# Pooling moved to VectorE, output chunks regrouped, and a ring of 14 weight slots

### What is the reference?

```python
def layer(x, kv_buf, pool_buf, gla_s0, pos0, ...):
    h = rmsnorm(x, norm1_g)
    proj = jnp.einsum('btd,de->bte', h, w_in)
    qa, ka, va, ub, qc, kc, vc, rc, ga = jnp.split(proj, points, axis=-1)
    ...
    out_a = ...                          # dilated window attention, (B, T, 768)
    u_ext = jnp.concatenate([pool_buf, ub], axis=1)
    out_b = pool_mix(u_ext, pos0, w_pool, pool_scale)   # trailing means over 2, 4, 8, 16 minus the token,
    ...                                                 # then a 128x128 map for each of the 4 groups
    out_c = ...                          # gated linear attention, per-head norm, gate, (B, T, 768)
    mix = jnp.concatenate([out_a, out_b, out_c], axis=-1)
    x = x + jnp.einsum('btm,md->btd', mix, w_o)
    h2 = rmsnorm(x, norm2_g)
    f = jax.nn.silu(jnp.einsum('btd,df->btf', h2, w_ffn_gate)) * jnp.einsum('btd,df->btf', h2, w_ffn_up)
    x = x + jnp.einsum('btf,fd->btd', f, w_ffn_down)
    return x, ka, va, new_pool, S_new
```

### What does the change do?

Five things are changed together. The pooling (sums, means, minus the token) runs on VectorE in the vc0 stage, its transposes and maps on TensorE after the second and third quarter of that stage. The order of loads and the slots of the 16 output chunks are new. The feed-forward's ring has 14 raw slots in place of 11 (two of them new, 21 and 22), behind three chunks that take the slots of the first three output chunks; the first three feed-forward chunks are split after output chunks 6, 8 and 10 in place of 9, 13 and 15. The last four output chunks are multiplied as one group, and two of the four turns of x1 go between them, the other two behind the first feed-forward chunk. The gain of the gated attention's norm is loaded once instead of four times over the heads, and earlier; the final norm's gain is loaded by SyncE behind the last chunk.

```diff
@@ -165,14 +165,18 @@
 IN_AT = (0, 4 * BW, 4 * BW + 4 * (CK + RANK))
 IN_W = (4 * BW, 4 * (CK + RANK), 4 * BW)
 RING = sum(IN_W)
-RAW_O = (20, 13, 5, 6, 10, 12, 7, 8, 14, 15, 4, 3, 16, 17, 18, 19)
-RAW_FF = (20, 5, 6, 11, 10, 12, 7, 8, 9, 4, 3)
+RAW_O = (20, 13, 5, 6, 10, 14, 15, 16, 17, 18, 19, 4, 12, 3, 7, 8)
+RAW_FF = (11, 6, 10, 9, 21, 22, 4, 20, 13, 5, 12, 3, 7, 8)
+
+SPLIT_AFTER = (6, 8, 10)
 def raw_slot(i):
     if i < N_IN:
         return (i + 2) % 3
-    return RAW_O[i - N_IN] if i < N_FFN0 else RAW_FF[(i - N_FFN0) % len(RAW_FF)]
+    if i < N_FFN0 + 3:
+        return RAW_O[i - N_IN] if i < N_FFN0 else RAW_O[i - N_FFN0]
+    return RAW_FF[(i - N_FFN0 - 3) % len(RAW_FF)]
 def split_slot(i):
@@ -252,7 +259,7 @@
             [late[:, 0:2048], tab[:, spent:spent + 2048], gen[:, 2048:4096], pool_mem[:, 0:2048], gen[:, gates_at:gates_at + 2048]]
         w_hi += [hi_ring[:, 0:2048], hi_ring[:, 2048:4096], hi_more]
         w_lo += [lo_ring[:, 0:2048], lo_ring[:, 2048:4096], lo_more]
-        raw += raw_more + [extra]
+        raw += raw_more + [extra, gen[:, 7888:9936], gen[:, 9936:11984]]
         psum = ctx.enter_context(nc.psum_tensor("psum", [P, 8, 512], F32))
         at = [0]
@@ -328,14 +334,11 @@
...
-        gf = area(D, base=4096)
-        h2 = area(KT, MINE)
-        sil = area(512)
-        f_tok = area(512)
-        squares = area(D)
-        yt = squares
-        final_squares = area(D, base=4096 + D)
-        h2_hi, h2_lo = h2_split[:, 0], h2_split[:, 1]
+        h2 = mix_whole
+        f_tok = area(512, base=4096 + KT * MINE)
+        sil = junk[:, 0:512]
+        squares = psum[0:MINE, 0:4, :].rearrange("p a b -> p (a b)")
+        gf, yt, final_squares = (raw[raw_slot(N_CHUNKS + n)] for n in range(3))
...
@@ -541,7 +544,7 @@
                 sp.wait_ge(wlo_done, split_done(N_IN - 1 if raw_slot(i) == 3 else N_IN - 2))
             elif raw_slot(i) in (5, 6, 7, 8):
                 sp.wait_ge(w_used, AT["rc1", 0 if raw_slot(i) < 7 else 1] + 1)
-            elif raw_slot(i) == 9:
+            elif raw_slot(i) in (9, 21, 22):
                 sp.wait_ge(st_out, 32)
                 sp.wait_ge(o_tr, 1)
@@ -582,7 +585,7 @@
                 if N_IN <= i < N_FFN0:
                     continue
-                b = before(split_slot, i) if i < N_IN else N_IN + (9, 13, 15)[i - N_FFN0] if i < N_FFN0 + 3 else i - 3
+                b = before(split_slot, i) if i < N_IN else N_IN + SPLIT_AFTER[i - N_FFN0] if i < N_FFN0 + 3 else i - 3
                 if b is not None:
                     act.wait_ge(w_used, b + 1)
                 for n in range(len(pieces(i))):
@@ -721,8 +724,11 @@
             for i in range(AT["vc0", 2], N_IN - 3):
                 load(sp, i)
-            for i in (N_IN + 1, N_IN - 3, N_IN - 2, *range(N_IN + 2, N_IN + 6), N_IN - 1, *range(N_IN + 6, N_CHUNKS)):
+            for i in (N_IN + 4, N_IN + 12, N_IN + 1, N_IN - 3, N_IN - 2, N_IN + 2, N_IN + 3, N_IN - 1, N_IN + 14, N_IN + 15,
+                      N_IN + 5, N_IN + 6, N_IN + 11, N_IN + 13, *range(N_IN + 7, N_IN + 11), *range(N_FFN0, N_CHUNKS)):
                 load(sp, i)
+            sp.wait_ge(wlo_done, split_done(before(raw_slot, N_CHUNKS)))
+            sp.dma_start(gf[0:MINE, :], bass.AP(gain_f.tensor, gain_f.offset, [[0, MINE], [1, D]])).then_inc(gf_in, 16)
             for n in range(2):
                 sp.wait_ge(y_done[n], n + 1)
                 sp.dma_start(y[:, 1024 * n:1024 * n + 1024], yt[0:MINE, 1024 * n:1024 * n + 1024]).then_inc(y_out, 16)
@@ -751,34 +757,10 @@
                 else:
                     pool.dma_start(cring[:, c % 2, :], cache_v[c - 2 * HA]).then_inc(c_in[c % 2], 16)
-            pool.wait_ge(consts_in, 16)
-            pool.wait_ge(pl_in, 32)
-            pool.wait_ge(u_ev, 3)
-            n = 0
...
-                pool.tensor_tensor(pooled[:, g, 0:OWN], pooled[:, g, 0:OWN], upx[:, g, PBUF:up_w], ALU.subtract).then_inc(pl_done, 1)
-                pool.tensor_tensor(pooled[:, g, OWN:MINE], pooled[:, g, OWN:MINE], ups[:, g, PBUF:us_w], ALU.subtract).then_inc(pl_done, 1)
-
+            pool.wait_ge(do_t, 1)
+            pool.dma_start(gn[0:MINE, :], bass.AP(gain_c.tensor, gain_c.offset, [[0, MINE], [1, DV]])).then_inc(gla_in, 16)
             pool.wait_ge(g_done, 3)
-            pool.wait_ge(pl_done, 2 * NPOOL)
...
@@ -788,12 +770,12 @@
             pool.wait_ge(qk_tr, 1)
             pool.dma_start(s0[0:DK, :], state_in).then_inc(gla_in, 16)
-            pool.dma_start(gn[0:MINE, :].rearrange("p (h v) -> p h v", h=HC),
-                           bass.AP(gain_c.tensor, gain_c.offset, [[0, MINE], [0, HC], [1, DV]])).then_inc(gla_in, 16)
             pool.wait_ge(gla_in, 32)
             pool.wait_ge(rc_sil, 1)
-            pool.tensor_tensor(rc[0:MINE, :], rc[0:MINE, :], gn[0:MINE, :], ALU.mult).then_inc(gr_done, 1)
+            for h in range(HC):
+                x = slice(DV * h, DV * h + DV)
+                pool.tensor_tensor(rc[0:MINE, x], rc[0:MINE, x], gn[0:MINE, :], ALU.mult).then_inc(gr_done, 1)
             pool.wait_ge(s_ev, 3 * HC)
             pool.dma_start(o_pg, S[2][0:DK, :]).then_inc(st_out, 16)
             pool.dma_start(o_sg, sn[0:DK, :]).then_inc(st_out, 16)
@@ -806,8 +788,6 @@
                 pool.tensor_tensor(h2_lo[:, 4 * q:4 * q + 4, :], h2[:, 4 * q:4 * q + 4, :], h2_hi[:, 4 * q:4 * q + 4, :].bitcast(F32),
                                    ALU.subtract).then_inc(h2l, 1)
-            pool.wait_ge(w_used, N_FFN0)
-            pool.dma_start(gf[0:MINE, :], bass.AP(gain_f.tensor, gain_f.offset, [[0, MINE], [1, D]])).then_inc(gf_in, 16)
             pool.wait_ge(gf_in, 16)
             for n in range(3):
@@ -1003,31 +983,47 @@
...
+            def u_turn():
+
+                pe.wait_ge(own_ev, 2)
+                pe.wait_ge(d_c, 6)
+                for g in range(NPOOL):
+                    mm = pe.transpose(psum[:, 5, MINE_U * g:MINE_U * g + MINE_U], u_tok[0:MINE_U, P * g:P * g + P],
+                                      ident[0:MINE_U, 0:MINE_U])
+                mm.then_inc(u_tr, 1)
+
+            def pool_maps():
+
+                pe.wait_ge(z_ev, 1)
+                pe.wait_ge(pl_done, 2 * NPOOL)
+                pe.wait_ge(pl_in, 32)
+                for g in range(NPOOL):
+                    mm = pe.matmul(psum[:, 5, MINE * g:MINE * g + MINE], wp[:, g, :], pooled[:, g, :], start=True, stop=True)
+                mm.then_inc(pl_mm, 1)
+
...
                 if t == 0:
                     pe.wait_ge(d_c, 6)
                     pe.wait_ge(ga_T, 2)
                     pe.wait_ge(wg_in, 32)
+                    pe.wait_ge(u_ev, 3)
+                if t == 2:
+                    pe.wait_ge(pl_sc, 1)
                 if t >= 2:
                     pe.wait_ge(z_ev, t - 1)
                 pe.matmul(psum[0:n, (5, 3)[t % 2], 0:CK], gaT[0:RANK + 1, GA_AT[t]:GA_AT[t] + n], wg2[0:RANK + 1, :],
                           start=True, stop=True).then_inc(z_mm, 1)
             by_tokens(pe, "vc0", 0, TILES, ALL, GLA_FREE(kc_ev, 3), {2: decode_turn, 4: gate_turn})
-            by_tokens(pe, "vc0", 1, TILES, ALL, None, values_of(0, 1, 2, 3))
+            by_tokens(pe, "vc0", 1, TILES, ALL, None, values_of(0, 1, 2, 3) | {4: u_turn})
             gates(0)
...
@@ -1045,14 +1041,6 @@
...
-            def pool_maps():
-
-                pe.wait_ge(pl_done, 2 * NPOOL)
-                pe.wait_ge(pl_in, 32)
-                for g in range(NPOOL):
-                    mm = pe.matmul(psum[:, 4, MINE * g:MINE * g + MINE], wp[:, g, :], pooled[:, g, :], start=True, stop=True)
-                mm.then_inc(pl_mm, 1)
-
...
@@ -1112,22 +1098,37 @@
             def o_chunks_back(*ks):
-                last = ks[-1] == KT - 1
+                for k in ks:
+                    pe.wait_ge(*arrived(N_IN + k, 0))
+                    row_quads(pe, N_IN + k, mix_whole[:, k, :], False, False)
+                for k in ks:
+                    row_pair(pe, N_IN + k, 0, mix_whole[:, k, :], False, False)
+                    row_pair(pe, N_IN + k, 1, mix_whole[:, k, :], False, False).then_inc(w_used, 1)
+
+            def h2_turn(q):
+                pe.wait_ge(x1_done, 4 + q + 1)
+                if q == 3:
+                    pe.wait_ge(n2, 1)
+                bank = (6, 7, 5, 6)[q]
+                for k in range(4):
+                    mm = pe.transpose(psum[:, bank, MINE * k:MINE * k + MINE], x1[0:MINE, 512 * q + P * k:512 * q + P * k + P], ident[0:MINE, 0:MINE])
+                mm.then_inc(h2_tr, 1)
+
+            def o_chunks_last(*ks):
+
                 for k in ks:
                     pe.wait_ge(*arrived(N_IN + k, 0))
                     mm = row_quads(pe, N_IN + k, mix_whole[:, k, :], False, k == KT - 1)
-                if last:
-                    mm.then_inc(o_bank, 1)
-                    for b in range(2):
-                        for k in ks:
-                            mm = row_pair(pe, N_IN + k, b, mix_whole[:, k, :], False, k == KT - 1)
-                        if b == 0:
```

(159 more changed lines are left out.)

17 lines of the change are left out of this document (removed).

### Where does the old version spend its time?

How to read it: one execution, slowest core, us unless ns; L and a number is a source line. 1 busy time by engine, 2 the same in 40 slices (tenths; PEclk the granted TensorE clock), 3 DMA queues, 4 the chain that set the end, 5 groups by cost and what they waited for, 6 DMA issues and landing times.

```text
span 829.3 us, 10219 instructions; the slowest of 8 cores (823.9 to 830.3 us)
## 1 busy us (share of the span) xinstructions
PE 799.4 (96%) x4400; PEld 561.7 (68%) x4400; DVE 480.4 (58%) x352; ACT 422.5 (51%) x367; POOL 49.0 (6%) x83
## 2 busy tenths in 40 slices
PE   5999999999999999999999999999999999999996
PEld 5999979877889778785325666666666555555553
DVE  4763352524333216222147888888888777787786
ACT  5822143414234207331128767777677666656665
POOL 0020000011000115300002000000000000000001
PEclk9999999999999999999998999999999999999998
DMA  8856245355523553979997999999999999999993
GB/s 263 281 161 203 93 177 226 140 186 166 188 92 93 170 167 127 325 266 328 277 319 241 334 345 347 342 329 341 343 348 333 335 340 349 334 340 338 345 344 111
DMA packets 34827, 215.32 MB, mean 260 GB/s; under 512 B 4989, under 2 KB 5038, under 8 KB 15694
## 3 DMA queue, kind: packets, MB, share of 16 engines
q1 hardware_dynamic: 32126, 203.67, 72.2%
q0 software_dynamic: 2368, 10.46, 4.3%
q10 hardware_dynamic: 288, 0.55, 0.3%
HBM read 212.89 MB, written 1.78 MB: 259 GB/s over the span
## 4 chain that ended last, share of the span: by engine, by line
PE 71%; DMA 20%; DVE 3%; ACT 3%; POOL 3%; issue 1%; SPq 0%; DVEq 0%; ACTq 0%; POOLq 0%
PE psum L602 17%; PE psum L604 16%; PE psum L603 16%; DMA w_raw_low_place<-in_w_down 14%; PE psum L676 9%; DMA w_raw_low_place<-in_w_up 4%; PE psum L610 3%; PE psum L617 2%; PE psum L638 2%; DMA w_raw<-in_w 2%; DVE w_lo L575 1%; ACT w_hi L570 1%; PE psum L868 1%; PE psum L1142 1%; POOL tab L767 1%; PE psum L932 1%
## 5 line engine op out<-in xcount | busy, mean ns | idle before, releaser
L575 DVE TENSOR_TENSOR w_lo_in<-w_raw,w_hi_in 128x1536 fp32r<-128x1536 f32 (+3 forms) x57 | 94.2, 1661 | 141.9 <-ACT w_hi_in L570 141.7
L602 PE MATMUL psum<-w_hi_in,inputs_split 128*128 128x384 f32 (+4 forms) x432 | 149.5, 346 | 0.3 <-ACT general L1283 0.3
L570 ACT ACTIVATE w_hi_in<-w_raw 128x1536 fp32r<-128x1536 f32 (+3 forms) x57 | 79.5, 1405 | 132.8 <-PE psum L604 66.1
L604 PE MATMUL psum<-w_lo_in,inputs_split 128*128 128x384 f32 (+4 forms) x432 | 144.4, 335 | 0.0
L603 PE MATMUL psum<-w_hi_in,inputs_split 128*128 128x384 f32 (+4 forms) x432 | 144.4, 334 | 0.0
L602 PEld LDWEIGHTS psum<-w_hi_in,inputs_split 128*128 128x128 f32 (+2 forms) x432 | 76.3, 177 | 21.9 <-issue 19.2
L602 PE MATMUL psum<-w_hi,h_split 128*72 128x512 f32 x220 | 87.7, 399 | 1.5 <-DVE w_lo L575 0.9
L603 PE MATMUL psum<-w_hi,h_split 128*72 128x512 f32 x220 | 86.6, 394 | 0.0
L604 PE MATMUL psum<-w_lo,h_split 128*72 128x512 f32 x220 | 86.6, 394 | 0.0
L603 PEld LDWEIGHTS psum<-w_hi_in,inputs_split 128*128 128x128 f32 (+2 forms) x432 | 76.5, 177 | 3.0 <-issue 0.2
L604 PEld LDWEIGHTS psum<-w_lo_in,inputs_split 128*128 128x128 f32 (+2 forms) x432 | 76.3, 177 | 2.9
(11 more groups left out here) (291 smaller groups left out, 1236.0 us busy)
## 6 DMA issues: line engine op xcount, KB each, us to landing
w_raw<-in_w SPq DMA_DIRECT2D x47, 768.0 KB, 5.9
w_raw_high_place<-in_w_gate SPq DMA_DIRECT2D x9, 1024.0 KB, 20.7
w_raw<-in_w_down SPq DMA_DIRECT2D x9, 1024.0 KB, 19.0
w_raw_low_place<-in_w_gate SPq DMA_DIRECT2D x8, 1024.0 KB, 21.9
w_raw_high_place<-in_w_up SPq DMA_DIRECT2D x8, 1024.0 KB, 19.2
w_raw_low_place<-in_w_up SPq DMA_DIRECT2D x8, 1024.0 KB, 20.2
w_raw_low_place<-in_w_down SPq DMA_DIRECT2D x8, 1024.0 KB, 28.2
w_raw<-in_w_up SPq DMA_DIRECT2D x8, 1024.0 KB, 29.2
```

The costliest lines, as they stand in the source:

```text
L570: act.activation(w_hi[split_slot(i)][:, x], raw[raw_slot(i)][:, x], ACT.Copy).then_inc(whi_done, 1)
L575: dve.tensor_tensor(w_lo[split_slot(i)][:, x], raw[raw_slot(i)][:, x], w_hi[split_slot(i)][:, x].bitcast(F32), ALU.subtract).then_inc(wlo_ ...
L602: pe.matmul(out, a_hi_, b_hi_, start=first, stop=False, skip_group_check=True)
L604: return pe.matmul(out, a_hi_, b_lo_, start=False, stop=last, skip_group_check=True)
```

### What were the times without the change?

| | before |
|---|---|
| median of 3 runs | 839.26 us |
| profiled execution | 832.23 us |
| its span on the core shown (of all cores: 823.9 to 830.3) | 830.3 us |
| PE busy | 799.4 us (96%) |
| DVE, ACT, POOL busy | 480.4, 422.5, 49.0 us |
| DMA | 215.32 MB, mean 260 GB/s |
| chain that ended last | PE 71%, DMA 20%, DVE 3%, ACT 3%, POOL 3% |

### Did it help?

Change in run time: -0.72%.

In the first measurement the change took 833.71 us (median of 6 runs) where before took 840.44 us: ratio 0.9928, 95% interval 0.9901 to 0.9954. In a later one it took 826.97 us where before took 833.79 us: 0.9932, 0.9912 to 0.9952. The ratios leave out slow runs (one of 883.58 us among the first six of before) and the medians don't, so the two need not divide exactly. The gain is thus about 6 to 7 us, half of the 12 us forecast. Its level differs from the later ones by as much as the gain, so a time is set only against the kernel before of the same measurement, and ratios are compared.

The account below looks back on a forecast made before the run. The prediction took weight transfer to bound the kernel from about 440 us. Filled gaps (about 8 us), two output chunks (3) and the final gain vector (1.7) made 839 less 12, about 827 us; 819 to 834 us in 8 of 10.

Parts of the forecast that it names:

- The kernel is bound by the transfer of weights from about 440 us on: From about 440 us to the end: weight transfer, not TensorE, sets the time; the end moves by DMA idle time filled.
- The gaps at 345 to 375 us and 435 to 450 us: Before and at the feed-forward's start: DMA shares of 0.80, 0.85, 0.81 leave 3.0, 2.3, 2.9 us to fill, about 8 us.
- the three added slots hold 9 us: Feed-forward ring, full at 11 before the feed-forward starts: three more slots hold 9 us of transfer, filling the 435 to 450 us gap.
- Two output chunks move into idle time: At 300 to 315 us, DMA share 0.30: two chunks waiting for GpSimd's pooling move there; at most 6 us, 3 counted.
- the gain vector: At the kernel's end: the final gain vector, about 0.6 MB, goes behind the last chunk, 1.7 us more.
- The regrouped last output chunks cover about half of 7.6 us: TensorE before the feed-forward, 429.07 to 435.84 us: regrouping covers about half of the 7.6 us chain; not counted in the sum.
- the pooling delays the splits: In the vc0 stage: VectorE's splits come late, the queue blocks, TensorE starves some 12 us before 440 us; 846 us; slower, 0.03.

### Why was the prediction wrong by half?

The forecast was 827 us, 12 us less than before; measured were 6 to 7 us less. (That the change took 826.97 us in one measurement is chance: the kernel before took 833.79 us there.) The main cause of what was won is transfer time of weights, and it takes two parts of the change together. One gets rid of a load that nobody had counted, the gain of the gated attention's norm (0.23 MB on GpSimd's queue), beside which the weights came at 194 GB/s in place of 339 for 15 us; the other, the longer ring, gives the freed time slots to fill. With the old gain load put back alone, the changed kernel took 833.27 us against 826.97 with the whole change and 833.79 for before (ratio to before 1.0001): the whole gain was gone, as the slowest core counts it. With three slots taken out of the ring of 14 alone it was gone too (ratio 1.003). The gain load changed alone in the kernel before won nothing (ratio 1.001), as its ring of 11 slots was full.

- *The kernel is bound by the transfer of weights from about 440 us on, so the end moves by the time that is filled before.* Right. From 480 to 795 us every kernel in the comparison loaded 340 or 341 GB/s per core, and 1.8 MB more by 480 us, with 0.7 MB less to load ahead of the last chunk (0.59 MB of it the final gain vector), make an estimate of 7.4 us; the mean span of the eight cores in the two profiles fell by 6.8 us. The Trainium skill's page "HBM Reference", section "Specifications (TRN2)", puts the share of a core at about 358 GB/s when both cores of a pair stream; the traces stay 5% below it.
- *The gaps at 345 to 375 us and 435 to 450 us, about 8 us.* They were filled, but little was won by it: 330 to 375 us loaded 14.6 MB for 13.5, and 435 to 480 us 15.3 MB for 14.0, together 2.4 MB or 7.0 us. But 300 to 330 us lost 1.5 MB (4.4 us), so the first two gaps took bytes that had come earlier before. And 390 to 435 us lost 0.7 MB (2 us), where SyncE, whose queue issues the loads, stands 12.5 us at a slot that comes earlier in the ring than before and is free only when the attention's output has been turned. That the three added slots hold 9 us was well sized: with 11 slots in the changed kernel 2.9 MB fewer came by 480 us, an estimate of 8.5 us, and the ratio rose from 0.9932 to 1.003, about 8 us. What they hold is the time that the stretch from 375 to 390 us gave.
- *Two output chunks move into idle time with the pooling done a stage earlier, worth 3 us.* This is the step that failed, first by its reading. In the kernel before, SyncE stood at input chunks in the idle stretch from 300 to 315 us (three waits of up to 17.5 us until 331 us); its wait of 4.6 us for the pooling came from 331.8 to 336.4 us, in a window with the DMA engines at 0.99. The changed load order puts the pair behind input chunks too, and SyncE stands 18.6 us at one of those; a third output chunk, issued at 321.8 us before, is issued at 330.9 us behind them (core 7 of both). 300 to 330 us loaded 2.4 MB in place of 3.9, a loss of 4.4 us and not a gain of 3. Nor would the term have been right with the queue unblocked: with these two chunks issued ahead of two input chunks, 1.9 MB more came by 330 us, 2.1 MB fewer from 330 to 375 us, and the time stayed (827.35 us against 833.34 for before, ratio 0.9922). The early idle time and the gaps behind it were the same bytes, and the sum counted both.
- *What the sum left out.* From 375 to 390 us the kernel before moved 194 GB/s at a DMA share of 0.97 on its slowest core, and 157 to 191 on six others. The forecast took only a share below 1 for a gap. This stretch gave 1.9 MB, 5.6 us, more than any other stretch. Without it the rest came to about nothing on the slowest core, and to 2.1 us on the mean core, in the runs with the load put back. So the forecast was half right by luck: the gaps, the pair and the gain vector, 8, 3 and 1.7 us in its sum, came to an estimate of 2.3 us (5.0 less 4.4, and 1.7), and the load that it had not counted gave more than these.
- *The regrouped last output chunks cover about half of 7.6 us.* Right, and worth little here. TensorE comes to the first output chunk 2.3 us later than before (375.4 for 373.1 us, mean of the cores); yet the feed-forward starts 1.2 us earlier (434.2 for 435.5). So some 3.5 us were covered, an estimate. The DMA engines were already busy there.
- *On the other side: the pooling delays the splits, TensorE starves by 12 us and the time ends at 846 us.* It didn't come to that (and 839 plus 12 would be 851 us). TensorE waits 1.8 us for ScalarE's copies around the pooling, as the waits of TensorE from 200 to 480 us in the profile of the change that took 826.97 us show:

```profile
PE psum L1015 <- ACT mix L1380: 1.0, 1, 1.0
PE psum L1015 <- ACT pooling_memory L1376: 0.8, 1, 0.8
```

### What carries over to other kernels?

Where the transfer sets the end, go by GB/s and not by the share of busy DMA engines: a stretch at full share and half the rate can hide a small load that costs more than it weighs. Count loaded bytes up to the time from which the transfer runs without a gap, for all cores; gaps on one queue are not independent, and a load moved forward is worth something only if a slot is free for the next one. Before a gap is put down to a wait, look at when that wait begins and ends. Free transfer time and free slots go together: either alone gave nothing here.

### What did the runs show of the hardware?

A load of 0.23 MB that repeats 192 numbers of one row of memory four times for each of 72 partitions took an estimate of 5.4 us of all 16 DMA engines, about 42 GB/s (core 7 of the kernel before, 375 to 390 us). The queue alone doesn't explain it: the attention state, 0.29 MB on the same queue, took 6.5% of 15 us, 1.0 us, in the change. On seven cores of before the gain landed in 18.1 to 20.0 us; on core 1 in 12.0 us, and there the window kept 344 GB/s. The Trainium skill's page "DMA: Bandwidth & Descriptors", section "Why small descriptors are slow (HBM only)", gives a fixed cost of about 3 cycles for each packet beside one for each 32 bytes. For pieces of 768 bytes that would be 27 cycles for 24, an estimate of 0.8 us for 0.23 MB in place of 0.7 us at 341 GB/s. The trace disagrees by several times, so the size of the pieces alone doesn't explain it. Nor does the repetition alone, which core 1 had as well. Whether it is the one row that all cores read at about the same time wasn't tried: the change both cut the load to a quarter and moved it to where the engines are idle.

The kernel before took 0.8% longer in one measurement than in two others (840.44 us against 833.34 and 833.79 us), as much as the change won. The rate from 480 to 795 us in two profiles of the change, 337 GB/s in the first of these measurements and 340 in a later one, fits that; whether the chip makes it, and what sets the rate, was not measured.
